# Two gather streams in other order: sums of a half's first token block alternate with dots of its second, in a one-core decoder kernel

## The chip, the core and the metric

The kernel runs on one NeuronCore of a Trainium2 chip. The metric is the device time of one launch in microseconds (us), lower is better. The program is one instruction list for each engine: TensorE (PE, its weight loads PEld), VectorE (DVE), ScalarE (ACT), GpSimd (POOL), and SyncE (SP), which issues most plain DMAs. The engines meet only at semaphores.

## The reference, cut to what matters

A decoder trunk for 512 tokens of width 1024: a gated-linear-attention layer (GLA), then a forgetting-attention layer (fox), each followed by a product-key expert mixer (PEER). The mixer is what the gathers are for:

```python
q = (xb @ w_q).reshape(TB, PH, 2, PEER_DQ // 2)
s = jnp.einsum('thpd,hpnd->thpn', q, sub_keys)
s_half, i_half = lax.top_k(s, K)
cand = s_half[:, :, 0, :, None] + s_half[:, :, 1, None, :]
top_s, top_c = lax.top_k(cand.reshape(TB, PH, K * K), K)
...
gate = jax.nn.softmax(top_s, axis=-1)
a = jax.nn.gelu(jnp.einsum('td,thkd->thk', xb, u_tab[idx]), approximate=False)
return jnp.einsum('thk,thkd->td', gate * a, v_tab[idx])
```

K is 16. Each token picks 8 x 16 = 128 experts out of 16384, and needs their rows of U (a dot with the token) and of V (a weighted sum). Everything is float32.

## The kernel before, in words

The 512 tokens are two halves of 256, a half is two blocks of 128 (a block fills the 128 partitions). Two layers and two halves make four routes, and each route makes one **window** of gathers. `PLAN` says which stages run beside which window: window 0 beside GLA and route of the second half, window 1 beside fox and route of the first half in layer 1, window 2 beside fox and route of the second, window 3 beside nothing.

A **gather** (L1522, GpSimd, indirect DMA) fetches 128 rows of 4 KB, 512 KB, into one of 12 slots of `ring`. A U gather serves expert k of 128 tokens, and VectorE forms 128 dots from it in one instruction (L851; it appears in the order of instructions as `ISA ring,dots<-ring,htok`, and a short `ISA dots` behind it). A V gather brings the 128 rows of one token, and TensorE sums them with two matmuls (L332, `acc<-ring,spread`), each in the trace with two records. Two gathers are a **step**. A block has 64 U steps and 64 V steps, a window 256 steps.

`STEPS` (L230 to L242) is the list of all steps in order, the same for all engines. Between the U steps and the V steps of a block stand gelu (ScalarE), the weights (L858, VectorE), their turn (`turn_weights`, L346, TensorE) and the spreading into `spread` (L1249, ScalarE); the turn comes `LEAD` = 3 steps behind the block's last dot.

Each engine weaves the steps into its own program of stage work:

- TensorE: `weave(us)` (L370) adds an amount to a credit and does steps while the credit covers their price, `pace = {"U": 2.3, "V": 0.8}` (L385). A U step costs TensorE nothing, and only counts. `project` (one weight tile, L418 or L424) calls `weave(3.5)`, a level of GLA adds `weave(1.8)`, and a unit of the fox attention (one head and one block) calls it three times with 1.0, 1.0 and 0.9. `finish` does what is left of the window.
- VectorE: before it takes a bank of PSUM that TensorE filled when it stood at step x, `catch_up(x)` (L883) does all dots up to step x + 2. During the top-16 search of a route, `work(us)` walks on by a credit of its own, `share = {"U": 1.6, "V": 2.4}` (L911).
- GpSimd: issues gathers up to six steps (12 slots) ahead, each behind a wait until its slot's earlier row was used; between them it does one multiplication per GLA level (L1557).
- ScalarE: takes banks of PSUM, gelu, spreading and `take_sums`.
- SyncE: loads the weight tiles, 512 KB each, four ahead.

A GLA level (eight of them) is two projections, two banks of products (L482), a masked copy (L974), and three operations of VectorE on 128 x 1024 (L991, L981, L985), with an exponential on ScalarE and the multiplication on GpSimd. A fox unit is scores (L644, L646, L648), the negative maximum (L1174), the exponential (L1471), the normalising (L1194, L1197), the transposing (L656) and the mixing (L666). After the stage's attention come eight projections of its output and sixteen of the route (`pq`), then the scoring of the keys (L566).

Of the kernel before, what the change touches and what calls it, by code (L numbers as in the profile page):

```python
# [69 lines left out]
LEAD = 3  # L70
# [22 lines left out]
def build(nc, xt, wt, mt, crow, ut, vt, cols, consts, masks, small, wgate, out):  # L93
    ctx = ExitStack()
    with ctx:
# [137 lines left out]
        BLOCK_STEPS = NSEL // PAIR  # L233
        TOKENS = [(g, i) for i in range(QUAD) for g in range(NQUAD)]
        STEPS, WINDOW_END = [], []
        for q in range(2 * NHALF):
            b0, b1 = TBH * q, TBH * q + 1
            u0, u1 = ([("U", b, i) for i in range(BLOCK_STEPS)] for b in (b0, b1))
            v0, v1 = ([("V", b, i) for i in range(BLOCK_STEPS)] for b in (b0, b1))
            STEPS += u0 + u1[:LEAD]  # L240
            STEPS += v0[:-LEAD] + u1[LEAD:] + v0[-LEAD:] + v1
            WINDOW_END.append(len(STEPS))  # L242
        at_step = {x: n for n, x in enumerate(STEPS)}
        u_end = {at_step["U", b, BLOCK_STEPS - 1]: b for b in range(TBH * 2 * NHALF)}
# [1406 lines left out]
```

## Time and profile before

| | us |
|---|---|
| median of 3 runs | 3523.61 (3522.97 to 3524.08) |
| profiled execution | 3524.07 |
| its span | 3522.3 |
| TensorE clock granted, mean | 0.816 of full |
| busy: PE, DVE, ACT, POOL | 2195.0, 2076.2, 394.5, 2469.0 |
| DMA, mean | 357 GB/s, 1257.66 MB |

How to read it: gathers start at 396 us and the last stretch of the span is window 3. The windows' first gathers start near 396, 1227, 2010 and 2836 us. The clock of TensorE has two levels in the rows, 0.50 (1.2 GHz) and 1.00 (2.4 GHz); a stretch between them is a mixture. POOL's busy time in a gather is the time of issuing it, not of moving its rows.

### The profile page before, as it was taken

The page shows a single profiled execution, that of the slowest core. Times are in us where ns is not written, and L with a number is a line of the kernel's source. Part 1 is how long each engine was busy: PE and PEld are TensorE (multiplying, and loading weights), DVE is VectorE, ACT ScalarE, POOL GpSimd, SP SyncE. Part 2 cuts the span into 40 slices and gives each one's busy share as a digit, 9 for nine tenths or more (in the row PEclk, how much of TensorE's full clock was granted, in tenths as well). Part 3 has the DMA queues.
Part 4 walks back from the last instruction along what each step waited for, and adds up shares of the span by engine and source line. Part 5 has one row for each costly group of instructions (what it writes and reads, how often), then busy time and mean ns, then how long its engine had stood idle before and what let it go on. Part 6 is the DMA issues. An engine that isn't in the chain of part 4 may idle for free. (4 is left out here: it accounts for less than half of the span.)

```text
span 3522.3 us, 29485 instructions
## 1 busy us (share of the span) xinstructions
PE 2195.0 (62%) x10056; PEld 1201.6 (34%) x10056; DVE 2076.2 (59%) x4390; ACT 394.5 (11%) x737; POOL 2469.0 (70%) x2117
## 2 busy tenths in 40 slices
PE   5858003687756778798737687799765720372077
PEld 3847002345641167334621176333551100010021
DVE  6864998524879167605789077512879358407900
ACT  2234001101100021101100021111110000000000
POOL 2564367776767778777867778467777777777775
PEclk7979556899879988698969988599788965796599
DMA  8657479899999999999999999699999999999999
GB/s 340 215 209 275 164 247 340 319 415 364 352 413 362 397 344 411 347 419 392 394 376 357 413 354 419 238 367 387 342 408 330 392 369 369 392 420 420 420 420 373
DMA packets 347311, 1257.66 MB, mean 357 GB/s; under 512 B 38416, under 2 KB 40592, under 8 KB 347168
## 3 DMA queue, kind: packets, MB, share of 16 engines
q0 software_dynamic: 294912, 1073.87, 78.3%
q1 hardware_dynamic: 45920, 158.87, 11.8%
q10 hardware_dynamic: 6336, 23.07, 1.9%
q8 instruction: 82, 1.34, 0.1%
q14 instruction: 61, 0.50, 0.0%
HBM read 1253.56 MB, written 2.10 MB: 356 GB/s over the span
## 5 line engine op out<-in xcount | busy, mean ns | idle before, releaser
L1522 POOL DMA_INDIRECT ring<-in_u,idx x1024 | 1254.7, 1225 | 473.2 <-issue 291.0
L851 DVE CUSTOM_DVE_ANT_0 ring<-ring,htok 128x1024 f32<-128x1024 f32 x1024 | 1227.5, 1223 | 607.5 <-DMA ring<-in_u,idx 598.4
L1522 POOL DMA_INDIRECT ring<-in_v,idx_by_k x1024 | 1030.4, 1006 | 382.4 <-issue 260.1
L332 PE MATMUL acc<-ring,spread 128*32 128x512 f32 x4096 | 941.3, 615 | 511.0 <-DMA ring<-in_v,idx_by_k 508.0
L332 PEld LDWEIGHTS acc<-ring,spread 128*32 128x32 f32 x4096 | 219.0, 111 | 1136.8 <-issue 1125.8
L418 PE MATMUL bank<-hT,wring 128*128 128x256 f32 x2048 | 461.9, 388 | 11.3 <-ACT tmp L1329 11.3
L418 PEld LDWEIGHTS bank<-hT,wring 128*128 128x128 f32 x2048 | 398.2, 196 | 77.3 <-issue 21.4
L1174 DVE TENSOR_REDUCE f_nm<-bank 128x1 f32<-128x128 f32 (+3 forms) x64 | 31.3, 491 | 326.3 <-PE bank L648 326.2
L1535 POOL TENSOR_TENSOR ring<-ring,htok 128x1024 f32<-128x1024 f32 x48 | 134.2, 2811 | 123.0 <-DMA ring<-in_mt 122.9
L346 PE MATMUL bank<-const,acts 128*128 128x128 f32 x8 | 3.5, 442 | 253.4 <-DVE acts L858 253.4
L1329 ACT ACTIVATE tmp<-bank 128x256 f32<-128x256 f32 (+3 forms) x212 | 90.7, 437 | 507.5 <-PE bank L418 361.5
L789 DVE CUSTOM_DVE_ANT_0 ring<-ring,htok 128x1024 f32<-128x1024 f32 x64 | 106.3, 1692 | 67.6 <-DMA ring<-in_mt 67.3
L418 PE MATMUL bank<-tmp,wring 128*128 128x256 f32 x512 | 118.0, 393 | 15.0 <-DVE xT L829 7.5
L436 PE MATMUL bank<-hT,const 128*128 128x256 f32 x128 | 47.3, 549 | 110.3 <-DVEq L921 61.7
L871 DVE SCALAR_TENSOR_TENSOR xT<-bank,mod,xT 128x128 f32<-128x128 f32 x64 | 17.2, 339 | 167.3 <-PE bank L366 167.3
L418 PEld LDWEIGHTS bank<-tmp,wring 128*128 128x128 f32 x512 | 100.3, 197 | 32.6 <-issue 10.3
L354 PE MATMUL bank<-const,idxf 128*128 128x128 f32 x8 | 2.1, 320 | 174.7 <-DVE idxf L1116 122.7
L974 DVE COPY_PREDICATED tmp<-levmask,bank 128x512 f32<-128x512 uint8 x32 | 22.6, 731 | 133.3 <-PE bank L482 133.3
L346 PEld LDWEIGHTS bank<-const,acts 128*128 128x128 f32 x8 | 1.5, 187 | 257.5 <-DVE acts L858 256.7
L1557 POOL TENSOR_TENSOR tmp<-tmp 128x1024 f32<-128x1024 f32 x16 | 46.2, 2890 | 55.7 <-ACT tmp L1360 45.8
L851 DVE DVE_READ_ACCUMULATOR2_ANT dots<- 128x1 f32 x1024 | 83.7, 82 | 0.0
L436 PEld LDWEIGHTS bank<-hT,const 128*128 128x128 f32 x128 | 36.2, 290 | 120.6 <-issue 61.9
(157 smaller groups left out, 2183.1 us busy)
## 6 DMA issues: line engine op xcount, KB each, us to landing
wring<-in_wt SPq DMA_DIRECT2D x224, 512.0 KB, 6.7
ring<-in_mt SPq DMA_DIRECT2D x68, 512.0 KB, 8.9
ring<-in_mt ACTq DMA_DIRECT2D x44, 512.0 KB, 4.5
ring<-in_u,idx POOLq DMA_INDIRECT x1024, 7.6
ring<-in_v,idx_by_k POOLq DMA_INDIRECT x1024, 7.2
xT<-in_xt SPq DMA_DIRECT2D x1, 2048.0 KB, 8.5
out_xt<-xT SPq DMA_DIRECT2D x2, 1024.0 KB, 10.1
htok<-in_crow SPq DMA_DIRECT2D x1, 512.0 KB, 9.3
```

Source lines behind the costliest of these rows:

```text
L332: mm = pe.matmul(acc[g * QUAD:(g + 1) * QUAD, c], spread[:, g, t * QUAD:(t + 1) * QUAD], ring[:, slot_of(s, i), 512 * c:512 * (c + 1)], st ...
L418: mm = pe.matmul(b[:, 0:HALF], w[:, c], src[:, c], start=c == 0, stop=c == DC - 1)
L436: mm = pe.matmul(b[:, 0:HALF], ones, hT[:, c], start=c == 0, stop=c == DC - 1)
L789: dve.tensor_tensor_reduce(w, w, c_row, 1.0, 0.0, ALU.mult, ALU.add, mod[:, j:j + 1])\
L851: dve.tensor_tensor_reduce(u, u, htok[:, b // TBH % 2, b % TBH], 1.0, 0.0, ALU.mult, ALU.add, dots[:, b % 2, k:k + 1]).then_inc(sem["dot_r ...
L871: ins = dve.scalar_tensor_tensor(x, bank_of(name)[:, i * P:(i + 1) * P], mod[:, 48 * l + 40 + c:48 * l + 41 + c], x, ALU.mult, ALU.add)
L974: freed(dve.copy_predicated(g_attn[:, tb], m, bank_of(name)[:].rearrange("p (a b) -> p a b", a=GLA_H)), name)
L1174: dve.tensor_reduce(f_nm[:, u % 2:u % 2 + 1], bank_of(name)[:, 0:keys], AX_X, ALU.max, negate=True)\
L1329: freed(act.activation(dst, src(b) if src else b, ACT.Copy, scale=scale), name)
L1522: pool.indirect_dma_start(ring[:, slot_of(s, i)], None, table, bass.IndirectOffsetOnAxis(ap=rows, axis=0))\
L1535: pool.tensor_tensor(ring[:, slot], ring[:, slot], c_row, ALU.mult).then_inc(sem["mod_scaled"], 1)
L1557: pool.tensor_tensor(g_kl, g_k, e3, ALU.mult).then_inc(sem["kl_ready"], 1)
```

## The change

The list of steps is built in another order. Before, a window ran: the first block's U steps and three of the second's, then 61 V steps of the first block, then the other 61 U steps of the second, then the last three V steps, then the second block's V steps. Now the 61 and 61 alternate, a V step and a U step in turn. Steps 0 to 66 and 189 to 255 of each window are as before, and so are the places of gelu, weights, turns and sums in the list.

```diff
@@ -238,7 +238,9 @@
             u0, u1 = ([("U", b, i) for i in range(BLOCK_STEPS)] for b in (b0, b1))
             v0, v1 = ([("V", b, i) for i in range(BLOCK_STEPS)] for b in (b0, b1))
             STEPS += u0 + u1[:LEAD]
-            STEPS += v0[:-LEAD] + u1[LEAD:] + v0[-LEAD:] + v1
+            for i in range(BLOCK_STEPS):
+                STEPS += v0[i:i + 1] + u1[i + LEAD:i + LEAD + 1]
+            STEPS += v1
             WINDOW_END.append(len(STEPS))
```

All later line numbers are two higher in the changed kernel. Three places show what moves. TensorE beside the GLA levels of window 0, before (a level is its two projections, `L418`, and the products, `L482`; `L332` are sums, four instructions to a step):

```order
L482 MATMUL bank<-tmp 128x128 x8
L332 MATMUL acc<-ring,spread 32x512 x28
L418 MATMUL bank<-hT,wring 128x256 x8
L332 MATMUL acc<-ring,spread 32x512 x16
L418 MATMUL bank<-hT,wring 128x256 x8
L482 MATMUL bank<-tmp 128x128 x8
L332 MATMUL acc<-ring,spread 32x512 x28
```

and now:

```order
L484 MATMUL bank<-tmp 128x128 x8
L334 MATMUL acc<-ring,spread 32x512 x8
L420 MATMUL bank<-hT,wring 128x256 x8
L334 MATMUL acc<-ring,spread 32x512 x4
L420 MATMUL bank<-hT,wring 128x256 x8
L484 MATMUL bank<-tmp 128x128 x8
L334 MATMUL acc<-ring,spread 32x512 x8
```

Seven steps and four of sums in a piece have become two and one; the U steps between them leave no row on TensorE.

VectorE between two of these levels, before (masked copies, the level's operations, the next masked copies):

```order
L974 COPY_PREDICATED tmp<-levmask,bank 128x512 x2
L991 TENSOR_TENSOR tmp<-tmp 128x1024
L981 TENSOR_TENSOR tmp<-tmp 128x1024
L985 SCALAR_TENSOR_TENSOR tmp<-tmp 128x1024
L974 COPY_PREDICATED tmp<-levmask,bank 128x512 x2
```

and now:

```order
L993 TENSOR_TENSOR tmp<-tmp 128x1024
L983 TENSOR_TENSOR tmp<-tmp 128x1024
L987 SCALAR_TENSOR_TENSOR tmp<-tmp 128x1024
L853 ISA ring,dots<-ring,htok 128x1024
L853 ISA dots 128x1
L853 ISA ring,dots<-ring,htok 128x1024
L853 ISA dots 128x1
L853 ISA ring,dots<-ring,htok 128x1024
L853 ISA dots 128x1
L853 ISA ring,dots<-ring,htok 128x1024
L853 ISA dots 128x1
L976 COPY_PREDICATED tmp<-levmask,bank 128x512 x2
```

Four dots (four or six in other levels) now stand between the level's last operation and the next masked copy, where there were none.

TensorE in one unit of the attention of window 1 (from its transposing to the scores of a later unit), before:

```order
L332 MATMUL acc<-ring,spread 32x512 x4
L656 MATMUL bank<-const,tmp 128x128
L332 MATMUL acc<-ring,spread 32x512 x4
L666 MATMUL bank<-tmp,kvmem 64x128
L332 MATMUL acc<-ring,spread 32x512 x8
L644 MATMUL bank<-kvmem,tmp 128x128
L646 MATMUL bank<-ncum,const 128x128
L648 MATMUL bank<-const 128x128
```

and now:

```order
L334 MATMUL acc<-ring,spread 32x512 x4
L646 MATMUL bank<-kvmem,tmp 128x256
L648 MATMUL bank<-ncum,const 128x256
L650 MATMUL bank<-const 128x128
L658 MATMUL bank<-const,tmp 128x128
L668 MATMUL bank<-tmp,kvmem 64x128
L334 MATMUL acc<-ring,spread 32x512 x4
```

Three or four steps of sums in a unit have become one, in one of the three places.

## Rows read from the trace of the kernel before

**Rows 1.** The page: busy tenths of the DMA engines in 40 slices of the span.

```profile
DMA  8657479899999999999999999699999999999999
```

**Rows 2.** The page's groups of instructions: gathers of U rows and of V rows.

```profile
L1522 POOL DMA_INDIRECT ring<-in_u,idx x1024 | 1254.7, 1225 | 473.2 <-issue 291.0
L1522 POOL DMA_INDIRECT ring<-in_v,idx_by_k x1024 | 1030.4, 1006 | 382.4 <-issue 260.1
```

**Rows 3.** Busy time by stretch: S0, S1 and S2; columns in the first row.

```profile
core 0: us, PE busy (x) PEld busy (x) DVE busy (x) ACT busy (x) POOL busy (x), PEclk, DMA share, GB/s
657.50:1000.90 343.40, 282.23 (x1505) 186.99 (x1505) 169.52 (x236) 40.30 (x66) 258.43 (x223) 0.94 0.95 375
1476.60:1775.70 299.10, 267.69 (x1150) 141.13 (x1149) 130.85 (x255) 35.79 (x97) 230.24 (x208) 0.91 0.99 393
2289.20:2604.90 315.70, 291.61 (x1294) 155.40 (x1292) 140.27 (x258) 45.85 (x99) 229.77 (x209) 0.92 0.95 370
```

**Rows 4.** DMA issues in S0 (first row) and S1 (second): weight tiles.

```profile
wring<-in_wt SPq DMA_DIRECT2D x39, 512.0 KB, 6.9
...
wring<-in_wt SPq DMA_DIRECT2D x24, 512.0 KB, 7.0
```

**Rows 5.** Busy time by stretch: attention in S1; last window, V rows, then U rows.

```profile
1540.00:1580.00 40.00, 39.77 (x182) 13.05 (x180) 3.99 (x13) 3.80 (x12) 30.25 (x33) 1.00 1.03 419
3032.00:3185.00 153.00, 112.27 (x463) 26.97 (x465) 6.37 (x11) 0.40 (x1) 115.73 (x122) 0.96 1.02 415
3185.00:3337.00 152.00, 6.75 (x30) 1.48 (x26) 141.86 (x231) 0.00 (x0) 115.00 (x122) 0.55 1.03 420
```

**Rows 6.** Groups of instructions, 657.5 to 838.2, the GLA levels.

```profile
L1522 POOL DMA_INDIRECT ring<-in_v,idx_by_k x115 | 113.3, 986 | 34.3 <-issue 29.7 <-PE acc L332 4.0 <-DVE dots L851 0.3
L1557 POOL TENSOR_TENSOR tmp<-tmp 128x1024 f32<-128x1024 f32 x6 | 15.3, 2555 | 3.9 <-ACT tmp L1360 3.7 <-PE bank L482 0.2
L482 PE MATMUL bank<-tmp 128*128 128x128 f32 x97 | 12.0, 275 | 0.0
```

**Rows 7.** Timeline of the GLA levels, 690 to 728: start, length, instruction.

```profile
696.41 0.73 DVE L974 COPY_PREDICATED tmp<-levmask,bank 128x512 f32<-128x512 uint8 x1 [24.01 <-PE bank L482]
...
711.81 3.72 PE L418 MATMUL bank<-hT,wring 128*128 128x256 f32 x16
...
727.74 0.74 DVE L974 COPY_PREDICATED tmp<-levmask,bank 128x512 f32<-128x512 uint8 x1 [23.76 <-PE bank L482]
```

**Rows 8.** Timeline of attention units in S2 at the full clock.

```profile
2339.95 1.94 PE L332 MATMUL acc<-ring,spread 128*32 128x512 f32 x16
...
2343.91 0.49 PE L648 MATMUL bank<-const 128*128 128x128 f32 x2
2344.33 1.91 PE L332 MATMUL acc<-ring,spread 128*32 128x512 f32 x8
2344.44 0.69 DVE L1174 TENSOR_REDUCE f_nm<-bank 128x1 f32<-128x512 f32 x1 [8.17 <-PE bank L648]
...
2391.68 0.49 PE L648 MATMUL bank<-const 128*128 128x128 f32 x2
```

**Rows 9.** Timeline of attention units ahead of S2, at the half clock.

```profile
2244.05 0.80 PE L648 MATMUL bank<-const 128*128 128x128 f32 x2
...
2251.47 0.80 PE L648 MATMUL bank<-const 128*128 128x128 f32 x2
```

**Rows 10.** Timeline, a dot and a gather in S1.

```profile
1748.06 1.23 DVE L851 CUSTOM_DVE_ANT_0 ring<-ring,htok 128x1024 f32<-128x1024 f32 x1 [0.79 <-DMA ring<-in_u,idx]
1748.38 1.72 POOL L1522 DMA_INDIRECT ring<-in_u,idx  x1 [0.30 <-issue]
```

**Rows 11.** Groups of instructions, 1432 to 1476, attention with U dots.

```profile
L851 DVE CUSTOM_DVE_ANT_0 ring<-ring,htok 128x1024 f32<-128x1024 f32 x26 | 30.5, 1220 | 0.0
L1522 POOL DMA_INDIRECT ring<-in_u,idx x15 | 19.1, 1271 | 5.1 <-issue 4.3 <-DVE dots L851 0.8
L1522 POOL DMA_INDIRECT ring<-in_v,idx_by_k x12 | 14.8, 1237 | 6.4 <-DVE dots L851 3.6 <-issue 2.7
```

## The prediction

> **What bounds the kernel now.** I read the page first, then where each window's gathers start, and then stretches of the three windows that have a stage beside them. The page [rows 1] says that the DMA engines work at nine tenths or more in all but one of the slices from the ninth to the end: the kernel is a stream of 2048 gathers of 512 KB, and its end is the end of that stream. The reader is to see next how fast the stream can go. In the last window, where no stage stands beside it, 122 gathers start in 152 us [rows 5], 1.245 us each at 420 GB/s, with U rows, and 122 in 153 us with V rows. A weight tile is also 512 KB and takes the same place. So a stretch has a floor of 1.245 us x (gathers + tiles), and what it lasts beyond that is lost. The same 1.245 is also what GpSimd needs to issue one gather, 0.94 us and 0.30 between: at full rate DMA and GpSimd are both at their limit, and anything that holds GpSimd is paid in full, unless tiles use the DMA meanwhile.
>
> The change acts between the first turn of a window's weights and the scoring of the route keys. I call these stretches S0, S1 and S2 [rows 3]. S0: 343.4 us, 223 GpSimd instructions, seven of them multiplications of the stage, so 216 gathers, and 39 tiles [rows 4]: floor 317.5, lost 26. S1: 299.1 us, 208 gathers, 24 tiles: floor 289, lost 10. S2: 315.7 us, 209 gathers, and as S1 24 tiles: floor 290, lost 26. Some 62 us is all there is to win here.
>
> **Part by part.** Nothing is added or removed: the same gathers, dots, matmuls. The steps 67 to 188 of a window change places, and by the table of costs in the walk (U 2.3, V 0.8) a pair of one V and one U now costs 3.1, against 0.8 for a V alone before. So the stages run past fewer steps early and more later.
>
> *The GLA levels in S0.* A level has two projections and a walk of 1.8: 8.8 of credit. That was 11 V steps (22 gathers), now 2.84 pairs, 5.7 steps: 11.4 gathers, half of them U. Before, a level took 31.3 us [rows 7], and GpSimd explains it: 22 x 1.245 = 27.4, its own multiplication 2.55 [rows 6], and 0.9 for gathers held up (the V gathers there have a mean of 986 ns [rows 6], 42 over the clean 944), 30.8 together. The DMA floor with two tiles was 29.9. After, the floor is 13.4 x 1.245 = 16.7. TensorE needs two projections at 3.72 [rows 7], the level's own 2.0 (12.0 us for six, [rows 6]), and three places with sums at 1.9 [rows 8], 15.1 us: hidden. GpSimd needs 11.4 x 1.245 + 2.55 = 16.7 plus what the dots do to it, and that is the term the forecast hangs on. A gather that comes up while a dot runs waits for the dot's end: the dot started at 1748.06 runs 1.23 us, the gather started at 1748.38 lasts 1.72 and ends 0.8 us behind the dot [rows 10]. It isn't the table that matters: twelve V gathers issued amid U dots had a mean of 1237 ns [rows 11]. Where 26 dots ran in 44 us [rows 11], 0.59 per us, U gathers had 1271 against 944 ns clean (115.0 us for 122 in [rows 5]), 0.33 more. In the levels dots will come at 5.7 per 19 us, 0.3 per us, and in proportion a gather loses 0.17, 1.9 per level, beside the 0.8 or 0.9 that the stage's long two-input operations cost already. That makes 19.4 us per level, 2.7 lost in each of seven intervals, 19 us; before, 1.4 was lost in each of five long ones, 7 us. **+12 us.** The bounds: no hold-up by dots gives 0 lost (-7), the dense 0.33 for all 11.4 gathers gives 1.8 more per level (+25).
>
> The Trainium skill (SBUF — State Buffer, "Who interferes with whom") says that a VectorE instruction with two SBUF inputs, which a dot is, shuts out a GpSimd instruction that reads SBUF, and infers that descriptor generation, which needs the write side, is not shut out by such an operation. The gather of [rows 10] is held to the dot's end, so for this form the row goes with the first half; by the second half alone the interleaved gathers would keep 0.94 us, which is the first rival.
>
> *The attention units in S1 and S2.* A unit (one head, one block of tokens) walks 2.9 of credit in three places: 3.6 V steps before, now 1.87 steps, 0.94 of each kind, 3.74 gathers with a floor of 4.66 us. What a V step costs TensorE depends on its company: two steps in one place (16 records) took 1.94 us, one step alone (8 records) 1.91 [rows 8]. So the three places cost 5.7 us a unit before, whether they held three steps or five, and now the 0.94 step costs 1.8: twice as dear per gather. In S2 five units took from 2343.91 to 2391.68, 9.6 us each [rows 8]; less 5.7, TensorE's own work is 3.9. After: 3.9 + 1.8 = 5.7. And the chain scores, negative maximum, normalising, transposing takes about 1.35 us (scores end at 2344.40, the maximum starts at 2344.44 and takes 0.69 [rows 8]; for the rest I put as much again); until now every gap in it held a V step, now one in three does: 0.68 x 1.35 = 0.9 idle, 6.6 us a unit. GpSimd needs 3.74 x (1.245 + 0.19) = 5.4 and isn't the limit. From unit 11 there are 21 units: 139 us, and 4 for starting at the half clock, 143; the 86 gathers in them (43 steps) have a floor of 107, so 36 lost, with 2 in what follows 38, against 26 now. **+12 us.** In S1 the scores are 128 or 256 keys wide. TensorE was 39.8 of 40 us busy at 33 gathers [rows 5], at 7.2 gathers a unit 8.7 us per unit, own work 3.0 to 3.2; after 3.1 + 1.8 + 0.9 = 5.8 for sixteen units, and GpSimd's 5.4 for the five narrow ones: 120 + 4 - 107 = 17, plus 2, against 10 now. **+9 us.** The bounds: without the chain's 0.9 and the dots' hold-up S2 loses 17 and S1 5 (-14 together against now); with the gathers at the dense price, 3.74 x 1.57 = 5.9, S1 loses 3 more.
>
> *The projections behind them* carry 1.13 pairs instead of 1.5 U steps each: 4.5 gathers and a tile, 6.9 us of floor, over 3.7 + 2.2 of TensorE and 3 of dots. The tile leaves GpSimd 1.2 us of slack, which hides the dots' hold-up, as it does now. Cover gone, it would be 0.2 x 4.5 = 0.9 per projection.
>
> *The top-16 search* starts nine steps sooner. Before, seven U steps were left in it, now eight U and eight V, each of these at 2.4 of VectorE's credit: more of the search is done earlier, and the last dot falls to the same time within 3 us. Zero. *The last window* has no stage: VectorE takes two dots (2.6 us) and TensorE one V step (1.91, or 3.8 at the half clock) per 5 us of stream. Zero.
>
> **Sum.** 12 + 9 + 12 = +33 on the profiled execution's 3524.07 us, which is half a microsecond off the median of the three runs: 3557 us, 0.9% slower. (A measurement here tells 0.2%, 7 us, from nothing.)
>
> **Rivals.** *Balance wins (faster).* If the interleaved gathers stay at 0.94 us and the dots' and the chain's waits fall together, the levels run at the floor (-7), S1 loses 5 instead of 10 (-5), S2 17 instead of 26 (-9): 3503. For it: V gathers average 1006 and U gathers 1225 ns over the kernel [rows 2], so most V gathers pass clean, and TensorE, saturated in S2, gets fewer sums there. Against it: the held gather of [rows 10], and that a V step alone costs as much as two. It decides if a gather beside a dot keeps under 1.05 us on average and a unit of S2 under 5.8 us. *It cancels (same).* The total of transfers is fixed and the stretches run at DMA shares of 0.95 to 0.99 [rows 3]; what levels and units lose, the later projections and the search give back, as they have GpSimd's slack: 3524. *The clock stays low in the attention (much slower).* At the half clock a unit took 7.4 us [rows 9]. With 0.94 V steps of 3.8 behind it it would take 11.0, or, if these fill its waits, 9.6; at 10.3 the 21 units of S2 take 216 us instead of 143, +73, and those of S1 at 8.8 (own work doubled, 6.2, and some waits filled) 185 instead of 124, +61: 3691. Against it: in the last window, with V steps alone, TensorE was 112 of 153 us busy and had 0.96 of the clock [rows 5], and the units ask for more than that. It decides if the first V steps of a unit don't bring the clock up.
>
> **Chances.** Forecast 0.51, balance 0.22, cancelling 0.20, clock 0.07. The forecast's own upper bound: the levels at the dense price (+13) and S1's 3 give 3573; a third of the attention at the low clock leads on to 3617. The low end is the balance case with the search's 3 us in each of three windows, 3494. The clock case and little else is left out: 3494 to 3617. Faster by over 0.2%: the balance case, 0.22. Within: the cancelling case and a part of the forecast, 0.22. Slower: 0.56.
>
> **What would show it.** Levels 19 to 20 us apart instead of 31 (16.7 would be balance). Mean of the V gathers above 1100 ns, that of the U gathers below 1225. Attention units from the eleventh on of 5.8 us in S1 and 6.6 in S2, at the full clock; 8 or more would be the clock case. S0 near 355, S1 308, S2 328 us. The last window's middle unchanged at 305 us for 244 gathers. It is wrong if the levels come at the floor, or if a loss shows behind the key scoring, where I put none.

## The result, and the profile after

The changed kernel takes 3574.10 us (median of three runs, 3567.68 to 3583.67) against 3523.61: a ratio of 1.0149, 95% interval 1.0123 to 1.0176, so 1.5% slower. The execution that was profiled is its fastest, 3567.68 us, 43.6 above the profiled one of before; the tables below compare these two.

The page of the changed kernel: the granted clock and the DMA engines in 40 slices, and the groups of gathers and sums.

```profile
PEclk8979557799988998689989988587997985577799
DMA  8557579898999999999999999576999999999999
...
L1524 POOL DMA_INDIRECT ring<-in_u,idx x1024 | 1207.2, 1179 | 432.6 <-issue 300.0
L334 PE MATMUL acc<-ring,spread 128*32 128x512 f32 x4096 | 1100.5, 673 | 446.4 <-DMA ring<-in_v,idx_by_k 441.2
L1524 POOL DMA_INDIRECT ring<-in_v,idx_by_k x1024 | 1055.2, 1031 | 491.5 <-issue 245.3
```

Against [rows 1] the stream of gathers has one new hole, "576" in the 26th to 28th slice, where it had "699". The gathers of U rows take 46 ns less on average, those of V rows 25 more [rows 2].

Busy time by stretch in the changed kernel, columns as in [rows 3]: S0, S1 and S2; then S2 cut into its attention units, up to their last mixing, and the projections behind them; then the middle of the last window, which answers to the last two of [rows 5].

```profile
651.50:1005.60 354.10, 299.28 (x1434) 183.73 (x1434) 179.15 (x266) 40.28 (x66) 267.25 (x220) 0.92 0.93 362
1482.00:1796.10 314.10, 272.01 (x1080) 134.61 (x1079) 153.22 (x293) 36.20 (x99) 229.56 (x208) 0.90 0.97 377
2307.10:2668.10 361.00, 315.02 (x1218) 154.92 (x1217) 160.68 (x289) 45.14 (x97) 222.96 (x208) 0.88 0.86 326
2307.10:2482.40 175.30, 155.33 (x568) 63.51 (x569) 78.42 (x156) 29.09 (x66) 85.15 (x83) 0.82 0.69 239
2490.00:2668.00 178.00, 156.07 (x642) 90.77 (x640) 78.26 (x127) 15.97 (x31) 131.65 (x120) 0.94 1.02 411
3090.00:3240.00 150.00, 83.52 (x240) 16.41 (x238) 73.82 (x120) 0.00 (x0) 113.70 (x120) 0.75 1.03 418
3243.00:3396.00 153.00, 87.75 (x256) 17.73 (x256) 71.78 (x117) 0.31 (x1) 115.79 (x123) 0.75 1.03 420
```

The loss sits in the units of S2: 83 gathers in 175 us at a DMA share of 0.69, while the projections behind them run at the floor (120 gathers and their tiles at 1.02) and the last window does its 1.245 us per gather as before. Stretch by stretch, from the times of the weights' turns and of the key scoring (windows are counted from 0):

| stretch, us | before | after | difference | forecast |
|---|---|---|---|---|
| start to first turn of window 0 | 657.5 | 651.5 | -6 | 0 |
| S0 | 343.4 | 354.1 | +10.7 | +12 |
| keys of window 0 to its second turn | 64.7 | 74.7 | +10 | 0 |
| on to window 1 | 411.0 | 401.7 | -9 | 0 |
| S1 | 299.1 | 314.1 | +15 | +9 |
| keys of window 1 to window 2 | 513.4 | 511.0 | -2 | 0 |
| S2 | 315.7 | 361.0 | +45 | +12 |
| keys of window 2 to its second turn | 68.9 | 73.1 | +4 | 0 |
| on to window 3 | 364.8 | 341.3 | -23.5 | 0 |
| last window, turn to turn | 315.0 | 313.7 | -1 | 0 |

What a unit of S2 now is shows in the timeline of the changed kernel (rows of other engines between are left out). The first rows are a V step that ran at the half clock, the rest is one whole unit at the full clock.

```profile
2391.68 0.66 PE L658 MATMUL bank<-const,tmp 128*128 128x128 f32 x4 [1.38 <-DVE tmp L1199]
2392.26 3.51 PE L334 MATMUL acc<-ring,spread 128*32 128x512 f32 x8
...
2398.87 0.49 PE L650 MATMUL bank<-const 128*128 128x128 f32 x2
2399.40 0.69 DVE L1176 TENSOR_REDUCE f_nm<-bank 128x1 f32<-128x512 f32 x1 [5.49 <-PE bank L650]
...
2400.19 0.49 DVE L1199 TENSOR_SCALAR tmp<-tmp,f_inv 128x512 f32<-128x512 f32 x1
2400.60 1.22 DVE L853 CUSTOM_DVE_ANT_0 ring<-ring,htok 128x1024 f32<-128x1024 f32 x1
...
2400.74 0.66 PE L658 MATMUL bank<-const,tmp 128*128 128x128 f32 x4 [1.38 <-DVE tmp L1199]
...
2401.32 1.91 PE L334 MATMUL acc<-ring,spread 128*32 128x512 f32 x8
...
2403.16 1.09 PE L668 MATMUL bank<-tmp,kvmem 128*64 128x128 f32 x8
2403.50 0.94 POOL L1524 DMA_INDIRECT ring<-in_v,idx_by_k  x1 [2.70 <-PE acc L334]
...
2406.28 0.49 PE L650 MATMUL bank<-const 128*128 128x128 f32 x2
```

From 2398.87 to 2406.28 are 7.41 us: TensorE's own work 4.19, the V step 1.84 until the next instruction starts, and 1.38 of waiting for the normalised rows. Four gathers come out of it, floor 4.98. Where the V step falls into the gap, the units are 6.0 us apart (2370.47 to 2382.40 has two of them). GpSimd waits 2.70 us for the V step to free its slots. The V gathers come after that, when the two dots are over, and pass nearly clean (1012 ns on average in the units). And the V step at 2392.26, of the same eight records, took 3.51 us: the clock was down.

### The profile page after: what moved, and what is told of

Same layout as the page of the kernel before. It is cut to its first block and busy times, and to the rows that moved or that the text cites. A ratio compares the mean times of both kernels' runs of the same rounds, so it can differ in the third digit from the quotient of the medians.

```text
span 3565.3 us, 29494 instructions
## 1 busy us (share of the span) xinstructions
PE 2352.6 (66%) x10056; PEld 1206.8 (34%) x10056; DVE 2072.1 (58%) x4390; ACT 398.1 (11%) x740; POOL 2446.2 (69%) x2117
## 5 line engine op out<-in xcount | busy, mean ns | idle before, releaser
L853 DVE CUSTOM_DVE_ANT_0 ring<-ring,htok 128x1024 f32<-128x1024 f32 x1024 | 1230.0, 1223 | 828.5 <-DMA ring<-in_u,idx 820.8
L1524 POOL DMA_INDIRECT ring<-in_u,idx x1024 | 1207.2, 1179 | 432.6 <-issue 300.0
L334 PE MATMUL acc<-ring,spread 128*32 128x512 f32 x4096 | 1100.5, 673 | 446.4 <-DMA ring<-in_v,idx_by_k 441.2
L1524 POOL DMA_INDIRECT ring<-in_v,idx_by_k x1024 | 1055.2, 1031 | 491.5 <-issue 245.3
L334 PEld LDWEIGHTS acc<-ring,spread 128*32 128x32 f32 x4096 | 238.3, 116 | 1189.2 <-issue 1178.7
L420 PE MATMUL bank<-hT,wring 128*128 128x256 f32 x2048 | 473.7, 390 | 11.2 <-ACT tmp L1331 11.1
L420 PEld LDWEIGHTS bank<-tmp,wring 128*128 128x128 f32 x512 | 97.4, 193 | 29.5 <-issue 16.7
L438 PE MATMUL bank<-hT,const 128*128 128x256 f32 x128 | 37.8, 461 | 86.6 <-DVEq L923 59.8
L658 PE MATMUL bank<-const,tmp 128*128 128x128 f32 x160 | 40.1, 359 | 56.9 <-DVE tmp L1199 56.9
L426 PE MATMUL bank<-wring,tmp 128*128 128x128 f32 x512 | 62.7, 287 | 14.8 <-ACT kvmem L1331 14.8
```

The costliest lines, as they stand in the source:

```text
L334: mm = pe.matmul(acc[g * QUAD:(g + 1) * QUAD, c], spread[:, g, t * QUAD:(t + 1) * QUAD], ring[:, slot_of(s, i), 512 * c:512 * (c + 1)], st ...
L420: mm = pe.matmul(b[:, 0:HALF], w[:, c], src[:, c], start=c == 0, stop=c == DC - 1)
L426: mm = pe.matmul(b[:, tb * P:(tb + 1) * P], src[:, c, tb * P:(tb + 1) * P], w[:, c], start=c == 0, stop=c == DC - 1)
L438: mm = pe.matmul(b[:, 0:HALF], ones, hT[:, c], start=c == 0, stop=c == DC - 1)
L658: mm = pe.transpose(b[:, kb * P:(kb + 1) * P], f_p[:, u % 2, kb * P:(kb + 1) * P], ident)
L853: dve.tensor_tensor_reduce(u, u, htok[:, b // TBH % 2, b % TBH], 1.0, 0.0, ALU.mult, ALU.add, dots[:, b % 2, k:k + 1]).then_inc(sem["dot_r ...
```

## The experiments

All ratios are to the kernel before on the same chip, with 95% intervals. The measured before there was 3516.51, 3521.49, 3518.07 and 3521.15 us in four sets.

**One window at a time.** The alternation is kept in one window q, the others have the old order.

```diff
-            for i in range(BLOCK_STEPS):
-                STEPS += v0[i:i + 1] + u1[i + LEAD:i + LEAD + 1]
-            STEPS += v1
+            if q == 0:
+                for i in range(BLOCK_STEPS):
+                    STEPS += v0[i:i + 1] + u1[i + LEAD:i + LEAD + 1]
+                STEPS += v1
+            else:
+                STEPS += v0[:-LEAD] + u1[LEAD:] + v0[-LEAD:] + v1
```

For window 0:

> Only window 0 alternates (beside the GLA levels). Theory A (the cost is local to each window: GpSimd held up by dots in the levels, clock and single sums in the attention): the stretch from the first turn of the weights to the key scoring takes 354 us as in the changed kernel, against 343 before, and the two last windows are as before: +5 to +12 us on the total. Theory B (the loss belongs to the second attention alone, the levels cost nothing): the total within 3 us of before.

For window 1:

> Only window 1 alternates (beside the attention with 128 and 256 keys). Theory A (local cost): +10 to +16 us, the stretch from turn to key scoring 314 us against 299. Theory B (a low clock that builds up over the windows): under +5 us, since the windows ahead and behind are as before.

For window 2:

> Only window 2 alternates (beside the attention with 384 and 512 keys). Theory A (local cost): +38 to +48 us, the stretch 361 us against 316, units 7.7 us apart. Theory B (the loss there is a matter of what the earlier windows left behind): under +20 us.

Measured: window 0 alone 3519.35 us, 1.0021 (0.9991 to 1.0052), S0 352.0, then 76.1 to the second turn (64.7 before). Window 1 alone 3533.08, 1.0051 (1.0024 to 1.0079), S1 316.3. Window 2 alone 3555.91, 1.0107 (1.0077 to 1.0137), S2 371.4. The profiled execution of the last was its slowest, 3575.42 us. Window 0 alone can't be told from nothing by its total; its stretch S0 is where it was expected. The three add up to 1.8%, which agrees with the 1.5% for the whole within these intervals, and more than half of it is window 2. So most of the loss is made beside the two attention stages, S2 above all. The stretch from window 2 to window 3, which shrank by 23.5 us in the changed kernel, took 344.2 and 347.2 us with window 0 or window 1 alone changed, where window 2 had the old order, and 362.6 with window 2 alone changed: what shortened it isn't the alternation.

**Does the clock make the attention slow?** A matmul of 512 columns without use is put ahead of the wait for the normalised rows, in the changed kernel and in the one before.

```diff
-                    pe.wait_ge(sem["pn_ready"], len(units) * hf + u + 1)
                     b = bank(f"pt{hf}.{u}", 2)
+                    pe.matmul(b[:], ident, const[:, 0:512], start=True, stop=True)
+                    pe.wait_ge(sem["pn_ready"], len(units) * hf + u + 1)
```

> The changed kernel with one more matmul of 128 x 512 on constants per attention unit, put between the scores and the wait for the normalised weights, in the bank that the transposes overwrite afterwards (added work, the output is the same). Theory C (the clock falls because of TensorE's 1.4 us gaps there, and half-clock sums at 3.5 instead of 1.9 us cost some 15 to 20 us in window 2): the clock in the attention of window 2 rises from 0.85 to above 0.95, units come at 7.0 instead of 7.7 us, total 12 to 20 us below the changed kernel (3552 to 3562). Theory D (the clock is a symptom; the chain and the single sums set the unit): the added matmul costs or gains within 5 us, 3569 to 3580.

> The order before with the filler matmul of 512 columns in front of each unit's transposing. Theory C: the filler pays where the attention runs at the half clock; before, the V steps kept the clock at full in the attention of S2, so S1 and S2 stay within 4 us of before (299 and 316) and only the half-clock units ahead of the first V step gain, 5 to 15 us over three windows: ratio 0.996 to 1.000. If the filler's gain of 0.6% in the changed kernel came from something other than the clock, it gives the same 0.6% here, 0.994.

Measured: with the filler the changed kernel took 3546.41 us, 1.0083 (1.0052 to 1.0113), 0.7% less; the old order took 3513.87, 0.9984 (0.9960 to 1.0007), which can't be told from nothing. Busy time by stretch in the changed kernel with the filler: S1 and S2, and the units of S2.

```profile
1494.00:1794.00 300.00, 272.70 (x1125) 136.63 (x1124) 153.57 (x292) 36.08 (x99) 230.63 (x207) 0.97 0.99 393
2286.00:2628.00 342.00, 310.60 (x1264) 152.50 (x1262) 160.75 (x291) 45.05 (x97) 221.91 (x207) 0.96 0.92 345
2286.30:2441.90 155.60, 148.55 (x613) 60.86 (x613) 77.84 (x156) 29.11 (x66) 85.93 (x83) 0.99 0.81 271
```

More work for TensorE, and S1 fell from 314 to 300 us, S2 from 361 to 342; the clock of the units rose from 0.82 to 0.99, and they took 156 us instead of 175. After the first the units are 7.5 us apart or less, where the changed kernel has some of 9.1 and 10.2. In that order the filler costs nothing, as its 1.02 us lie in the 1.38 of the gap. So 14 us of S1 and 19 of S2 are the clock in this pair of executions. S1 at the full clock is within 1 us of before, and the 26 us that S2 keeps I put down to the gap and the single V steps. The attention ahead of window 2 gained as well (511 to 492 us from the keys of window 1), and 17 us went the other way from window 2 to 3 (341 to 359), so that the total fell by less than its parts.

The clock isn't the same in every execution of this order. The units of S2 with window 2 alone changed, then in the one-input and the PSUM kernel of the sections below, all three without the filler:

```profile
2286.60:2469.90 183.30, 160.90 (x571) 66.23 (x571) 80.08 (x160) 29.80 (x68) 85.74 (x85) 0.80 0.69 234
2256.60:2439.80 183.20, 163.05 (x569) 67.13 (x569) 77.58 (x112) 29.08 (x66) 78.35 (x84) 0.78 0.68 230
2293.50:2449.20 155.70, 135.75 (x567) 57.13 (x567) 78.35 (x156) 29.12 (x66) 84.45 (x82) 0.95 0.78 267
```

Nearly the same work takes 183 us at 0.78 and 0.80, 175 at 0.82, and 156 at 0.95, as with the filler; the gap is there in all of them, 1.38 us and 1.47 in the one-input kernel. So the time of the units follows the clock, S2 comes out anywhere from 346 to 371 us, and the gap alone doesn't settle what the clock does. What does isn't known.

In the old order S1 and S2 had 2.5 and 6.4 us more with the filler, and the stretch ahead of window 2, where ten units run at the half clock [rows 9], had 21 less: there it is of use, in S2 it is a load.

**What do two-input dots cost GpSimd?** The dots sum the gathered row alone. They leave out the product with the tokens and the write back of it.

```diff
-                    dve.tensor_tensor_reduce(u, u, htok[:, b // TBH % 2, b % TBH], 1.0, 0.0, ALU.mult, ALU.add,
-                                             dots[:, b % 2, k:k + 1]).then_inc(sem["dot_ready"], 1)
+                    dve.tensor_reduce(dots[:, b % 2, k:k + 1], u, AX_X, ALU.add).then_inc(sem["dot_ready"], 1)
```

> The order before, with each dot replaced by a plain sum over the gathered row (one input, and the product is not written back into the row): it leaves out the product with the tokens. It separates what the dots' two inputs do to GpSimd. Theory G (a gather that comes up beside a two-input dot waits for its end): U gathers, 1225 ns on average before, fall under 1.10 us outside the stretches that DMA bounds, and the whole is 10 to 30 us faster than before where GpSimd was the limit. Theory D (DMA is the limit, GpSimd only waits for free descriptors): gather means and total stay within 0.3%.

> The same replacement in the alternating order. Theory G: the levels of S0 come 16.7 to 17.5 us apart instead of 19.5, the gathers there have a mean of 0.95 to 1.05 us instead of 1.27, and S0 falls from 354 to about 338 us; the attention stretches S1 and S2, which I put down to TensorE, stay within 5 us (314 and 361). Theory D: levels stay at 19.5 us, S0 at 354. If S2 falls as well by over 15 us, the dots have a part in the attention units too.

Measured: the old order 3432.66 us, 0.9767 (0.9732 to 0.9802); the alternation 3514.62, 0.9984 (0.9955 to 1.0013). The page of the old order with one-input dots:

```profile
L851 DVE TENSOR_REDUCE dots<-ring 128x1 f32<-128x1024 f32 x1024 | 1210.1, 1213 | 546.5 <-DMA ring<-in_u,idx 535.9
L1521 POOL DMA_INDIRECT ring<-in_u,idx x1024 | 963.0, 940 | 658.9 <-DVE dots L851 397.7
```

A piece takes VectorE nearly as long as before (1213 ns against 1223; the read-out of 82 ns behind a dot is gone), but the U gathers fell from 1225 ns to 940, the clean value. The old order gets 2.3% faster, some 82 us, far more than the 10 to 30 I had expected. So it isn't the length of VectorE's operation that holds the gathers; whether it is the second input or the write back, the tokens in PSUM tell below. Gathers in the GLA levels, first in the changed kernel (656.8 to 793.6), then in the alternation with one-input dots (642 to 763):

```profile
L1524 POOL DMA_INDIRECT ring<-in_u,idx x39 | 52.2, 1339 | 11.3 <-issue 9.8 <-DVE dots L853 1.2 <-PE bank L484 0.3
L1524 POOL DMA_INDIRECT ring<-in_v,idx_by_k x38 | 45.8, 1204 | 11.3 <-issue 10.1 <-PE bank L484 0.6 <-PE acc L334 0.6
```

```profile
L1523 POOL DMA_INDIRECT ring<-in_u,idx x38 | 41.7, 1096 | 11.0 <-issue 6.7 <-DVE dots L853 4.0 <-PE bank L484 0.3
L1523 POOL DMA_INDIRECT ring<-in_v,idx_by_k x39 | 39.3, 1007 | 11.6 <-issue 10.4 <-PE acc L334 0.9
```

Seven intervals of levels took 19.5 us each in the changed kernel and 17.3 with one-input dots, and S0 fell from 354 to 335. S1 and S2 took 311 and 368 us, against 314 and 361 (361 was expected to hold within 5, and the units' clock was 0.78): no gain shows, so the dots' inputs have no visible part in the attention. The alternation costs 2.2% where no dot holds a gather (0.9984 over 0.9767) and 1.5% where dots do. That it spares hold-up isn't shown by this: over S0, S1 and S2 a gather took 1.11 us on average before (703 us for 633) and 1.13 after (708 us for 629), and what differs that way between the two pairs of executions is the stretch from window 2 to 3 (-23.5 us there, -3.9 here) and S2 with its clock.

**Groups of two steps.** V V U U in place of V U V U, and then the same with the filler.

```diff
-            for i in range(BLOCK_STEPS):
-                STEPS += v0[i:i + 1] + u1[i + LEAD:i + LEAD + 1]
-            STEPS += v1
+            for i in range(0, BLOCK_STEPS - LEAD, 2):
+                n = min(2, BLOCK_STEPS - LEAD - i)
+                STEPS += v0[i:i + n] + u1[i + LEAD:i + LEAD + n]
+            STEPS += v0[-LEAD:] + v1
```

> Alternates in groups of two steps (V V U U) instead of one. Theory P (a V step alone costs TensorE 1.91 us and two in one place 1.94): a unit of S2 sheds 0.4 to 0.8 us, so S2 falls from 361 to 343 to 352 us and S1 from 314 to 300 to 310; S0 stays at 350 to 358, as dots come at the same rate. Total 3550 to 3562 on the chip of the first comparison, 0.3 to 0.6% under the change. Theory C (the clock alone decides in the attention): S2 stays at 355 to 375 us with a granted clock that toggles.

> Groups of two steps, with the filler matmul. Groups of two took 364 us in S2 with a granted clock of 0.76 in the units, the single steps 361 with 0.83. Theory C (the clock hides what the grouping saves): with the filler the clock is at 0.93 or more and S2 is below the 342 us of the single steps with filler, 325 to 338, S1 290 to 299. Rival (grouped steps wait for rows and for each other in a ring of six steps): S2 stays at 342 to 360 at the full clock, and the wait shows as idle time of TensorE ahead of the sums.

Measured: 3608.74 us, 1.0263 (1.0223 to 1.0303), slower than single steps by 1.1%; with the filler 3531.67, 1.0082 (1.0044 to 1.0120), S2 338 us and S1 306, where 290 to 299 was expected. The expectation of a gain without the filler fell, and the experiment didn't test what it was built for. A timeline of TensorE in S2, groups of two with filler:

```profile
2390.81 1.91 PE L335 MATMUL acc<-ring,spread 128*32 128x512 f32 x8
2392.65 1.09 PE L670 MATMUL bank<-tmp,kvmem 128*64 128x128 f32 x8
2393.67 1.91 PE L335 MATMUL acc<-ring,spread 128*32 128x512 f32 x8
```

The two V steps of a group don't stand in one place: a place is worth 1.0 or 0.9 of credit and a V step 0.8, so they fall into two places one after the other, at 1.91 each, and the next unit has none. Such a group gives units of 9.2 and 5.8 us in turn with the filler, and up to 11.3 without it. Busy time by stretch, the units of S2 without and with the filler:

```profile
2329.00:2498.00 169.00, 150.13 (x514) 62.74 (x513) 71.44 (x143) 27.11 (x62) 76.54 (x77) 0.76 0.67 232
```

```profile
2290.60:2438.00 147.40, 139.70 (x580) 57.90 (x579) 76.45 (x152) 28.50 (x65) 82.67 (x81) 0.99 0.81 282
```

The same work at a clock of 0.76 and of 0.99: this order is the one that the clock hurts most, and the one where the filler gives most, 1.8% (1.0082 over 1.0263), against 0.7% in the changed kernel and 0.2% or nothing in the old order. Whether two V steps in one place would be cheaper in the alternation stays open, as does why a few stretches without a stage were longer in the first of the two (356.6 us from window 2 to 3, against 340.6).

**The tokens of the first block in PSUM.** The rows to multiply with are copied by ScalarE into the accumulator, which is idle until the window's first V step; the dots of the window's first block read them there. Nothing is left out.

```diff
+            def tokens_to_acc(r):
...
+                act.activation(acc[:].rearrange("p a b -> p (a b)"), htok[:, r % 2, 0], ACT.Copy)\
+                   .then_inc(sem["acc_tok"], 1)
...
+                tok = htok[:, b // TBH % 2, 1] if b % TBH else acc[:].rearrange("p a b -> p (a b)")
...
-                    dve.tensor_tensor_reduce(u, u, htok[:, b // TBH % 2, b % TBH], 1.0, 0.0, ALU.mult, ALU.add,
+                    dve.tensor_tensor_reduce(u, u, tok, 1.0, 0.0, ALU.mult, ALU.add,
```

> The order before; the tokens of each window's first block are copied into the accumulator in PSUM, which is idle until that window's first V step, and the 512 dots of these blocks read them there, so a dot has one input in SBUF and one in PSUM. Nothing is left out. Theory G, sharpened (it is the second SBUF input that holds the gathers): the gathers beside these dots stay at 0.94 us, U gathers fall from 1225 to about 1080 ns on average, and of the 82 us that one-input dots gave, those of the first blocks come, 35 to 65 us: ratio 0.982 to 0.990. Rival (the write back or any long two-operand form holds them, wherever the operands lie): ratio 0.998 to 1.003.

> The same in the alternating order. There the first block's dots run ahead of the alternation too, so they gain the same in these stretches; the 59 us that one-input dots gave here include the levels' (17 of S0), which belong to the second block and stay. Theory G: 25 to 45 us less than the change, ratio to before 1.002 to 1.008, S0 stays at 350 to 356, and the alternation costs more on top of it than in the kernels of the study (over 1.5%). Rival: ratio stays 1.015.

Measured: the old order 3464.88 us, 0.9860 (0.9837 to 0.9883); the alternation 3545.55, 1.0089 (1.0067 to 1.0111), just above the expected 1.002 to 1.008, with S0 at 358 us where 350 to 356 was expected, S1 at 311 and S2 at 346. The timeline of the old order with the tokens in PSUM:

```profile
2109.55 1.22 DVE L854 CUSTOM_DVE_ANT_0 ring<-ring,acc 128x1024 f32<-128x1024 f32 x1
2110.30 0.94 POOL L1538 DMA_INDIRECT ring<-in_u,idx  x1 [0.30 <-issue]
...
2110.70 1.22 DVE L854 CUSTOM_DVE_ANT_0 ring<-ring,acc 128x1024 f32<-128x1024 f32 x1
2111.54 0.94 POOL L1538 DMA_INDIRECT ring<-in_u,idx  x1 [0.31 <-issue]
```

Dots one behind the other, and every gather in these rows takes 0.94 us; in [rows 10] one took 1.72, and elsewhere in the kernel before 1.99:

```profile
494.73 1.22 DVE L851 CUSTOM_DVE_ANT_0 ring<-ring,htok 128x1024 f32<-128x1024 f32 x1
494.77 1.99 POOL L1522 DMA_INDIRECT ring<-in_u,idx  x1 [0.30 <-issue]
```

The same run holds its own counterpart: in its S1 (1451.8 to 1749.8) the dots are those of a second block, which still read the tokens in SBUF, and there the gathers are as slow as ever.

```profile
L1538 POOL DMA_INDIRECT ring<-in_u,idx x98 | 125.9, 1285 | 30.6 <-issue 28.7 <-DVE dots L854 1.3 <-PE acc L332 0.6
```

The product is still written back in both, so it is the second input in SBUF that holds them. The Trainium skill (SBUF — State Buffer, "Who interferes with whom") has the rule that an operation with two SBUF inputs shuts out a GpSimd operation that reads SBUF; these rows agree, as a gather takes its row numbers from `idx`, which lies in SBUF. Whether making the descriptors would by itself go free, as the page infers, these runs don't separate.

This bears on the stretch from window 2 to window 3. Gathers of U rows in it, before (2674 to 3039), after (2741 to 3083), and in the old order with the tokens in PSUM (2640 to 2980):

```profile
L1522 POOL DMA_INDIRECT ring<-in_u,idx x134 | 155.6, 1161 | 40.8 <-issue 39.9 <-PE acc L332 0.9
```

```profile
L1524 POOL DMA_INDIRECT ring<-in_u,idx x136 | 139.5, 1025 | 41.5 <-issue 40.9 <-PE acc L334 0.6
```

```profile
L1538 POOL DMA_INDIRECT ring<-in_u,idx x134 | 125.6, 937 | 41.3 <-issue 33.6 <-DVE dots L854 6.5 <-PE acc L332 1.2
```

The stretch took 365, 341 and 340 us. Where the dots have two inputs in SBUF it came out anywhere from 341 to 365 us in the kernels of this study, whatever the order; in the five whose first blocks have no such dots it took 334 to 340 (the fifth is the next one below). So the -23.5 us are for the most part hold-up that this execution happened to miss. What decides it, I take it to be whether gathers and dots fall into step, but no run shows that by itself.

**The filler only where it is of use.** On top of the tokens in PSUM, old order, the filler in the last attention stage and only ahead of the window's first V step.

```diff
+                    if hf == 1 and STEPS[begun[0]][0] == "U":
+                        pe.matmul(b[:], ident, const[:, 0:512], start=True, stop=True)
```

> The order before, the tokens of the first blocks in PSUM, and the filler matmul in the last attention stage only, in the units that run ahead of the window's first V step (in the kernel before these ten took 7.4 us each at the half clock, with the filler 4.6 to 5.6). Theory C: these units come 4.6 to 5.6 us apart, the stretch from the second turn of window 1 to the first of window 2 falls from 433 us by 15 to 25, S2 stays at 315 without the 6 us that the filler cost in it: ratio 0.978 to 0.983. Rival (this stretch is a stretch of the DMA stream, and a faster unit only meets fuller queues): the stretch stays within 5 us of 433 and the ratio at 0.986.

Measured: 3445.78 us, 0.9808 (0.9777 to 0.9840), better than both kernels of the study. Busy time from the second turn of window 1 to the first of window 2, with the filler, then without it:

```profile
1829.00:2246.00 417.00, 320.26 (x1459) 173.20 (x1458) 270.13 (x615) 57.84 (x105) 261.04 (x264) 0.90 0.96 374
```

```profile
1824.00:2257.00 433.00, 330.30 (x1440) 179.36 (x1441) 270.58 (x619) 57.88 (x105) 260.75 (x264) 0.84 0.93 362
```

The same 264 GpSimd instructions in 16 us less, and S2 took 307 us instead of 315. The units went from 7.4 us to 4.6, 4.9 and 5.6, but for the first three with a filler, which were still 6.2 to 7.7 apart.

## Why the prediction was right in part

The forecast was 3557 us and slower; it is 3574 and slower, in the range. By its steps:

- **S0** (+12): 10.7 in the profiled execution. The levels came 19.5 us apart (19.4 forecast), and the cause holds: without the second input 17.3, near the 16.7 that I gave for gathers that nothing holds. The closeness is partly luck: a gather lost 0.33 us there (1339 and 1204 ns over 940), not the 0.24 of the sum, and 11 fell to a level, not 11.4.
- **S1** (+9): +15, but not for the reasons that I gave. With the clock up it is 1 us above before, so the chain's wait and the single V steps are nearly all hidden there, and the clock, which I put at 4 us of start-up, costs 14.
- **S2** (+12) is the term that failed: +45. I had 143 us for the units and 185 behind them, and it was 175 and 186. A unit at the full clock is 6.0 or 7.4 us rather than 6.6, as TensorE's own work is 4.19 us and not 3.9; at two units in three with the gap that makes 6.9, some 6 us over 21 units. 20 us of the units are the clock: they go when TensorE has something to do in the gap. Some 6 us of the 32 stay unexplained. The clock rival was dismissed with 7 in 100, as a unit asks for more of TensorE than the last window did; but the last window's gaps are short, 0.59 us in each 2.5 (V steps at 3050.82 and 3053.31 of the kernel before), and not 1.38 in each 7.4, and in the changed kernel that gap came with a clock that changed between its two levels (1.2 and 2.4 GHz), in the units 0.82 on average. The rival as I had it, low throughout, didn't come about (3691): it had 134 us in S1 and S2, and 33 of them came. The step "4 us for starting at the half clock" is the one to name.
- **A slip in both attention sums**: they take off the floor of 86 gathers, 107 us, but 21 units of 3.74 make 79, and the changed kernel has 83 in the units of S2. With 79 my own numbers would have given 9 us more in S1 and in S2 each, +18 and +21.
- **Projections** (0): at the floor, DMA share 1.02.
- **The search** (0, 3 us): +10 in window 0, 0 in window 1 and +4 in window 2. In window 0 the next stretch gives 9 back, so that the second turn is late and the window's end isn't. The kernels with window 0 alternating took 75 to 77 us for this stretch, so that isn't chance. What in the search takes the 10 us wasn't tried.
- **Last window** (0): 303 us for 243 gathers, as forecast.
- **Gather means**: U below 1225, as said (1179); but 18 of these 47 us went from window 2 to 3, where the alternation has no part. V above 1100, which missed (1031). They are held in the levels (1204) and in the projections behind the units of S2 (1154), but in the units themselves a V step frees two slots when the dots are over (1012), and more than two thirds of the V gathers lie outside S0 to S2.
- The **balance rival** didn't come about, and its true part, if it has one, isn't shown: the alternation costs 1.5% with dots that hold the gathers and 2.2 to 2.3% where they don't (1.0089 over 0.9860 with the tokens in PSUM), but the gathers of S0 to S2 were not held less than before.

The sum of errors: S1 6 and S2 33 too little, the search and the start 8 too little together, and 23 from window 2 to 3 and 9 in window 0 the other way. That the sum came nearer than its terms is luck.

## What to carry to other kernels

When the order of filler work is changed around a stage with a chain across engines, count the gaps that lose their cover twice: once for their own length, and once for TensorE's clock at the work that follows, which shows in the granted clock and in the same instruction taking 1.91 and 3.51 us. The second part differs from one execution to the next, 0.78 to 0.95 here, so look at more than one trace before giving it a number. A matmul without use in the gap is a cheap test of that, and a repair only where it has no other work to hold up. Before moving VectorE's work about to spare GpSimd, look at where its operands lie: one input in PSUM gave 1.4%, and none of the orders tried here gave anything.

## What the runs showed of the hardware

- A gather issued from GpSimd beside a 1.22 us VectorE operation takes 0.94 us if that has one SBUF input (U gathers 940 ns on average beside 1024 sums of 1213 ns) or one in SBUF and one in PSUM (937 in the stretch above), and 1.72 or 1.99 us in the rows above with two in SBUF. It isn't held each time: in the last window, beside the same dots, 122 gathers took 115.0 us, 0.94 each [rows 5]. With one-input dots the old order was 2.3% faster.
- ScalarE wrote the tokens into both banks of the accumulator in one operation, and a dot that reads there takes as long as from SBUF, 1216 against 1224 ns.
- Units of 6.0 to 7.4 us, most of them with 1.38 us (one-input kernel 1.47) of idle time for TensorE, went with a granted clock of 0.78, 0.80, 0.82 and 0.95 in four kernels, and took 183, 183, 175 and 156 us; with 0.52 of idle time it was 0.99, in 156 us.
